# A mixture-of-experts list put in another order on chip: items ranked by rows, wide and narrow ones in turn

**Trace summary.** The page is one execution under the profiler, slowest core; times in us unless marked ns, Lnnn a source line. Parts: engine busy times, 40 slices in busy tenths (PEclk is TensorE's granted clock), DMA queues, the critical chain, the costliest instruction groups (busy, mean ns, idle before and its releaser), DMA issues.

```text
span 1582.3 us, 29140 instructions
## 1 busy us (share of the span) xinstructions
PE 1451.6 (92%) x10620; PEld 804.0 (51%) x10621; DVE 481.4 (30%) x1227; ACT 425.0 (27%) x668; POOL 301.6 (19%) x202
## 2 busy tenths in 40 slices
PE   5999998999997899999989999999999999889997
PEld 5999886688796333333433443343334433223442
DVE  5296366400124313212222222223222222212221
ACT  5433446322222122121122222122222212121222
POOL 5453254455511010010000001000100000100001
PEclk9999999899997899999999999999999999989999
DMA  7223112223428899999999999999999999999996
GB/s 209 83 80 107 54 54 67 73 93 101 166 74 346 319 352 393 407 401 413 400 393 392 388 371 387 399 397 401 402 400 396 385 387 400 402 398 397 398 393 224
DMA packets 122152, 470.68 MB, mean 297 GB/s; under 512 B 12614, under 2 KB 47954, under 8 KB 89288
## 3 DMA queue, kind: packets, MB, share of 16 engines
q1 hardware_dynamic: 113688, 452.97, 73.1%
q0 software_dynamic: 7392, 17.27, 4.6%
q10 hardware_dynamic: 1040, 0.00, 0.0%
HBM read 459.11 MB, written 17.96 MB: 302 GB/s over the span
## 4 chain that ended last, share of the span: by engine, by line
PE 62%; DMA 22%; DVE 9%; issue 4%; ACT 2%; POOL 1%; POOLq 1%; ACTq 0%; SPq 0%; DVEq 0%
PE bank L1623 21%; DMA ring<-in_w_gate_up 13%; PE bank L1651 10%; PE bank L1336 7%; PE bank L1337 6%; PE bank L1338 6%; DMA y_acc<-work,idx 5%; PE bank L1658 4%; DMA work<-hf_rows,idx_next 3%; PE bank L1636 2%; PE bank L1595 1%; DVE work L1266 1%; PE bank L1567 1%; PE bank L1419 1%; PE bank L1633 1%
## 5 line engine op out<-in xcount | busy, mean ns | idle before, releaser
L1623 PE MATMUL bank<-ring,work 128*32 128x512 f32 (+2 forms) x3968 | 592.7, 602 | 35.9 <-DMA ring<-in_w_gate_up 20.7
L1623 PEld LDWEIGHTS bank<-ring,work 128*32 128x32 f32 (+2 forms) x3968 | 171.8, 119 | 395.4 <-issue 345.8
L1651 PE MATMUL bank<-ring,work 128*32 128x256 f32 (+1 forms) x2160 | 166.9, 456 | 12.2 <-DVE work L1286 8.0
L891 ACT COPY work<-bank 128x512 f32<-128x512 f32 x64 | 37.5, 586 | 483.4 <-PE bank L1623 483.4
L1251 DVE COPY sc<-sc 128x2 f32<-128x2 f32 x32 | 5.4, 169 | 435.7 <-POOLq L657 435.7
L1658 PE MATMUL bank<-ring,work 128*64 128x512 f32 (+1 forms) x544 | 137.5, 612 | 0.0
L1651 PEld LDWEIGHTS bank<-ring,work 128*32 128x32 f32 x2160 | 89.6, 111 | 85.5 <-issue 30.4
L1336 PE MATMUL bank<-buf_s,h_high 128*128 128x256 f32 x384 | 113.1, 295 | 5.2 <-ACT ring L714 2.5
L1337 PE MATMUL bank<-buf_s,h_high 128*128 128x256 f32 x384 | 110.6, 288 | 0.0
L1338 PE MATMUL bank<-buf_s,h_low 128*128 128x256 f32 x384 | 110.4, 287 | 0.0
L648 POOL DMA_INDIRECT y_acc<-work,idx x16 | 23.4, 1460 | 414.4 <-issue 414.4
(11 more groups left out here) (301 smaller groups left out, 1946.4 us busy)
## 6 DMA issues: line engine op xcount, KB each, us to landing
ring<-in_w_gate_up SPq DMA_DIRECT2D x256, 1024.0 KB, 19.2
ring<-in_w_down SPq DMA_DIRECT2D x128, 1024.0 KB, 19.6
ring<-in_w_in SPq DMA_DIRECT2D x23, 1024.0 KB, 5.1
work<-in_x SPq DMA_DIRECT2D x8, 512.0 KB, 6.5
ring<-in_w_out SPq DMA_DIRECT2D x4, 1024.0 KB, 4.9
ring<-in_w_branch_b SPq DMA_DIRECT2D x4, 768.0 KB, 4.3
ring<-in_w_branch_a SPq DMA_DIRECT2D x4, 768.0 KB, 4.3
hf_rows<-work SPq DMA_DIRECT2D x4, 512.0 KB, 9.3
```

The lines of the kernel that those rows point to most:

```text
L891: ae.copy(gu_tok[:, r, :], bank[:, r, :]).then_inc(gu_out_a, 1)
L1623: ins = pe.matmul(bank[rows, b, :], xgT[:, k, slots], ring[:, k, cols * BW:(cols + 1) * BW], start=(k == 0), stop=(k == KD - 1))
L1651: ins = pe.matmul(y_bank[c * QW:(c + 1) * QW, to:to + n], act[:, j, tile * QW:(tile + 1) * QW], ring[:, s, at + col:at + col + n], start=( ...
```

**Old kernel.**

| | before |
|---|---|
| median of 3 runs | 1585.5 us (1583.24 to 1586.66) |
| profiled execution | 1584.0 us, span 1582.3 us |
| mean granted TensorE clock | 0.969 of full speed |
| PE (TensorE matmul) busy | 1451.6 us, 92% of the span |
| PEld (weight loads) busy | 804.0 us, 51% |
| DVE (VectorE) / ACT (ScalarE) / POOL (GpSimd) busy | 481.4 / 425.0 / 301.6 us |
| loads of expert weights | 256 + 128 transfers of 1024 KB |
| HBM read / written | 459.11 MB / 17.96 MB |

**Task.**

```
def moe_block(x, norm2_g, w_router, b_router, w_gate_up, b_gate_up, w_down, b_down):
    logits = (hf @ w_router + b_router).astype(jnp.float32)     # hf: rms_norm(x), 512 x 1024
    top_v, top_e = lax.top_k(logits, TOP_K)                     # 4 of 32
    gates = jax.nn.softmax(top_v, axis=-1)
    ...
    def expert_rows(args):
        xblk, e = args                                          # up to 128 rows of one expert
        gu = xblk @ w_gate_up[e] + b_gate_up[e]
        gate, up = gu[:, :D_EXPERT], gu[:, D_EXPERT:]
        gate = jnp.minimum(gate, SWIGLU_LIMIT)
        up = jnp.clip(up, -SWIGLU_LIMIT, SWIGLU_LIMIT)
        act = (up + 1.0) * (gate * jax.nn.sigmoid(SWIGLU_ALPHA * gate))
        return act @ w_down[e] + b_down[e]
    ...
    return x + (sum over a token's experts of gate weight * expert row)
```

**Change tried.** GpSimd's computation of the swap goes. VectorE makes one key for each item: 64 times its rows, plus 2^17 for item 0, minus its own number so that no two are equal, and minus 2^18 for numbers at or past the count. TensorE spreads the keys to all partitions by a product with ones; each item's rank is the count of keys above its own. Then ranks in the first half go to the even positions and ranks in the second half to the odd ones (for an odd count, shifted by one but for item 0), so that the item with the fewest rows stands last. `order` takes the place of `swap` in the product that lays the list out.

```diff
             count = ends[:, E - 1:E]   (was: cmpn, max, cmpe, reduce for the smallest item)
+            half, odd, jump, key_add, key = (tiny[:, c:c + 1] for c in (7, 8, 9, 10, 11))
+            step(ve.tensor_scalar(half, count, 0.5, -0.25, ALU.mult, ALU.add))
+            step(ve.tensor_scalar(key_add, pcol[:, 0:1], count, -2.0 * FIRST, ALU.is_ge, ALU.mult))
+            step(ve.tensor_scalar(half, half, ROUND, None, ALU.add))
+            step(ve.tensor_tensor(key_add, key_add, pcol[:, 3:4], ALU.add))
+            step(ve.tensor_scalar(half, half, -ROUND, None, ALU.add))
+            ve.tensor_scalar(jump, half, -2.0, 1.0, ALU.mult, ALU.add)
+            step(ve.scalar_tensor_tensor(out=odd, in0=half, scalar=-2.0, in1=count, op0=ALU.mult, op1=ALU.add))
+            step(ve.tensor_tensor(odd, odd, pcol[:, 4:5], ALU.mult))
...
+            step(ve.scalar_tensor_tensor(out=key, in0=tiny[:, 3:4], scalar=float(MI), in1=key_add,
+                                         op0=ALU.mult, op1=ALU.add))
+            ve.tensor_scalar(keys, ident[:, 0:MI], key, None, ALU.mult).then_inc(key_ready, 1)
...
+            rank, behind, at = (tiny[:, c:c + 1] for c in (12, 14, 15))
+            ve.wait_ge(key_spread, 1)
+            step(ve.tensor_scalar(order, bank[:, 5, 0:MI], -0.5, key, ALU.add, ALU.is_gt))
+            step(ve.tensor_reduce(rank, order, AX_X, ALU.add))
+            ve.tensor_scalar(behind, rank, 2.0, count, ALU.mult, ALU.is_ge)
+            step(ve.scalar_tensor_tensor(out=at, in0=rank, scalar=2.0, in1=odd, op0=ALU.mult, op1=ALU.subtract))
+            step(ve.scalar_tensor_tensor(out=at, in0=behind, scalar=jump, in1=at, op0=ALU.mult, op1=ALU.add))
+            ve.tensor_scalar(order, slots_iota[:, 0:MI], at, None, ALU.is_equal).then_inc(meta_ready, 1)
...
-            pe.wait_ge(swap_ready, 1)
+            pe.wait_ge(key_ready, 1)
+            pe.matmul(bank[:, 5, 0:MI], ones[:, :], keys, start=True, stop=True).then_inc(key_spread, 1)
             pe.wait_ge(meta_ready, 1)
             for c in range(4):
-                ins = pe.matmul(bank[0:1, 6, c * MI:(c + 1) * MI], meta[:, c:c + 1], swap, start=True, stop=True)
+                ins = pe.matmul(bank[0:1, 6, c * MI:(c + 1) * MI], meta[:, c:c + 1], order, start=True, stop=True)
```

More of the change, by code:

```diff
@@ L77, in hybrid_layer @@
     NEG = -1e30
+    FIRST = 2.0 ** 17
     SCALE = float(HD) ** -0.5
@@ L172, in hybrid_layer @@
         dist = pt[:, 0:P].bitcast(I32)
+        MI = 64
         slots_iota, slots_twice = pt[:, 0:T], pt[:, T:T + P]
-        minus_e = pt[:, T + P:T + P + E]
-        swap = pt[:, T + P + E:T + P + E + 64]
-        swaps = pt[:, T + P + 96:T + P + 104]
+        order = pt[:, T + P:T + P + MI]
+        keys = pt[:, T + P + MI:T + 2 * P]
         halves = pt[:, T + 2 * P:T + 3 * P]
@@ L206, in hybrid_layer @@
         iota_e = sb("iota_e", [P, E])
-        pcol = sb("pcol", [P, 3])
+        pcol = sb("pcol", [P, 5])
         tiny = sb("tiny", [P, 16])
-        MI = 64
         meta_i = sb("meta_i", [1, 4 * MI], I32)[:, :]
@@ L241, in hybrid_layer @@
         pair_sum = scf[:, 1408:1408 + 2 * TT * E].rearrange("p (t k e) -> p t k e", t=TT, k=2)
-        meta_sum = scf[:, 1664:1664 + 8]
         bank = ctx.enter_context(nc.psum_tensor("bank", [P, 8, 512], F32))
@@ L305, in hybrid_layer @@
         gu_out_a, gu_out_b, gu_t = sem("gate_up_out_a"), sem("gate_up_out_b"), sem("gate_up_transposed")
-        ends_ready, swap_ready = sem("ends_ready"), sem("swap_ready")
+        key_ready, key_spread = sem("key_ready"), sem("key_spread")
         gates_ready, gatesT_t, gatesT_e, bsum_done, bsum_read, bias_added = (
@@ L594, in _ @@
                       allow_small_or_imprecise_dtypes=True)
-            pool.iota(minus_e, pattern=[[-1, E]], base=0, channel_multiplier=0,
-                      allow_small_or_imprecise_dtypes=True)
+            step(pool.iota(pcol[:, 3:4], pattern=[[1, 1]], base=0, channel_multiplier=-1,
+                           allow_small_or_imprecise_dtypes=True))
+            step(pool.memset(pcol[:, 4:5], 1.0))
+            pool.memset(pcol[0:1, 3:4], FIRST)
+            pool.memset(pcol[0:1, 4:5], 0.0)
             pool.iota(aux[:, :, :, 0], pattern=[[P, TT], [0, E]], base=1, channel_multiplier=1,
                       allow_small_or_imprecise_dtypes=True).then_inc(consts2, 1)
-            pool.wait_ge(consts2, 1)
-            pool.memset(minus_e[:, 0:1], NEG).then_inc(consts2, 1)
             pool.wait_ge(out_done, len(OUT_ORDER))
@@ L610, in _ @@
                                     bounds_check=T - 1, oob_is_err=False).then_inc(x_gathered, 16)
[L612 to L620, removed]
             pool.wait_ge(meta_loaded, 1)
@@ L1162, in _ @@
             step(ve.reciprocal(gsum, gsum))
-            ve.wait_ge(consts2, 2)
+            ve.wait_ge(consts2, 1)
             ve.tensor_tensor(aux[:, :, :, 1], masked, gsum.unsqueeze(2).to_broadcast([P, TT, E]),
@@ L1183, in _ @@
             step(ve.tensor_tensor_scan(ends, nblk, nblk, 0.0, ALU.add, ALU.bypass))
[L1185 to L1189, removed]
+            count = ends[:, E - 1:E]
+            half, odd, jump, key_add, key = (tiny[:, c:c + 1] for c in (7, 8, 9, 10, 11))
[7 more added lines that the diff above has]
+            step(ve.tensor_tensor(odd, odd, pcol[:, 4:5], ALU.mult))
             step_v = Steps(ve, dve_moe)
@@ L1216, in _ @@
                                          op0=ALU.mult, op1=ALU.add))
-            ve.tensor_copy(meta[:, 3:4], ends[:, E - 1:E]).then_inc(meta_ready, 1)
+            step(ve.tensor_copy(meta[:, 3:4], count))
+            rank, behind, at = (tiny[:, c:c + 1] for c in (12, 14, 15))
[6 more added lines that the diff above has]
+            ve.tensor_scalar(order, slots_iota[:, 0:MI], at, None, ALU.is_equal).then_inc(meta_ready, 1)
             ve.wait_ge(metarow_done, 1)
```

**Estimate beforehand.** The prediction took TensorE (wide items) and weight transfers (narrow items) to bound the loop in turns; alternating them gives 1585.5 - 10 (steady transfers) - 16 (end) + 1 (preparation) = 1560.5 us, predicted as 1560 us, between 1548 and 1575.

**Outcome.** Run time went up by 0.62%.

| | before | after |
|---|---|---|
| median, 8 runs each | 1586.74 us | 1596.39 us |
| profiled execution, span | 1584.0, 1582.3 us | 1594.56, 1592.5 us |
| list laid out for the engines | 510.1 us | 512.7 us |
| first product of item 1 | 558.71 us | 560.55 us |
| first product of item 31, the last | 1547.17 us | 1558.37 us |

The ratio to before is 1.0062 (95% interval 1.0040 to 1.0084): 0.6% slower. Of the 10.2 us between the two spans the 30 items from the first product of item 1 to that of item 31 hold 9.4 us: 988.5 us before, 997.8 us after. The mean granted TensorE clock was 0.969 before and 0.972 after, so the clock as a whole isn't what made the difference.

The account below looks back on a forecast made before the run.

Parts of the forecast that it names:

- A narrow item costs TensorE 27.2 us: Loop, TensorE: narrow items take 27.8 and 26.5 us with weights there; alternating, a pair costs 36.6 + 27.2 = 63.8 us.
- Transfers need about 65 us a pair: Loop, weight loads, gathers and adds: at about 400 GB/s an item takes about 32.5 us, a pair about 65 us.
- A steady 400 GB/s saves 10 us: Loop, sixteenth to thirty-ninth slices: they average 396 GB/s; at a steady 400 their 949 us shrink by 10 us.
- The end saves 16 us: Last item: its 25 us of TensorE work, formerly after nearly all transfers, now overlaps them; 16 us net saved.
- The preparation costs 1 us: Before the loop: a product and about five dependent VectorE operations replace GpSimd's chain, costing about 1 us.
- The way to slower that was named: Loop: ring passes no surplus to narrow items, each takes 31.5 us, a pair 68.1, time 1620 us; slower given 0.05.

**Why the prediction was wrong.**

The main cause of the outcome: in the alternating list every narrow item stands between two wide ones, and there it is held by a chain of two transfers. The add of the previous wide item's rows to HBM (9.2 us) must land before the gather of the next wide item's rows (8.9 us) is issued. (Items are narrow with up to 64 rows, class 1 with up to 96 and class 2 above; only one is class 2.) The narrow items went from 28.3 us to 29.4 us on average, 15 of them 15 us. Those of class 1 went from 37.0 to 36.6 us, since a narrow item follows each (the gap between items and the transposes for the next rows are shorter) and their small waits for weights went too: 14 of them give 6 us back. That is +9.4 us in the loop; with 1.8 us that it began later and 1.0 us less behind it this makes the 10.2 us between the two profiled spans. The medians differ by 9.7 us (1586.7 to 1596.4 us, ratio 1.0062, interval 1.0040 to 1.0084). With the gather no longer behind the add, all work kept, the alternating list took 1582.9 us, 0.9954 of before, and the old list with the same edit 0.9955: without the chain the two orders don't differ. With the whole new preparation but the old list the time was that of before (0.9993).

Point by point:

- **A narrow item costs TensorE 27.2 us, the mean of 27.8 and 26.5 us read in the trace before, and a pair 63.8 us.** This step failed. The two items that were read stood beside a wide one on one side only. The first followed a wide item and held the wait for VectorE behind the add; the second preceded a wide item and held the wait for the gather. Their rows in the kernel before:

```profile
971.22 1.09 PE L1633 MATMUL bank<-ident,work 128*128 128x128 f32 x4 [2.05 <-DVEq L1295]
972.24 3.95 PE L1623 MATMUL bank<-ring,work 128*64 128x512 f32 x12
...
1006.60 0.87 PE L1595 MATMUL bank<-ident,work 96*128 96x96 f32 x8 [2.20 <-DMA work<-hf_rows,idx_next]
```

Behind its wait the first item also ran 12 products in 3.95 us that took 2.79 us in the second. Between two wide items both waits come: 29.4 us on average, and 65.9 us a pair over the last 14 pairs. The kernel before already held two narrow items that stood so, in places 8 and 22, and they took 29.5 and 29.2 us. The average of the two that were read was taken as the work of a narrow item; it was neither that (24.3 us, when chain and weights were both relieved) nor its time in the new order.
- **Transfers need about 65 us a pair.** Too low by about 1 us. With the chain freed the later pairs took 66.2 us at 397 GB/s, which makes 26.3 MB, where 26.0 MB at 400 GB/s were put in. The kernel before took 65.9 us a pair over its loop, class 2 item included. So the transfers left next to no room for a gain in the steady part.
- **A steady 400 GB/s saves 10 us.** It didn't come. The weak stretch before, 374 GB/s in 890 to 956 us, went, as forecast (398 after). But the class 2 item came to stand in place 2 with the ring full, and 560 to 692 us fell from 397 to 362 GB/s. With that item in place 30 the stretch had 395 GB/s and the time stayed at 1597.5 us: with the chain in place, a better fed ring didn't shorten the whole.
- **The end saves 16 us.** This step failed too. It took the last item to begin with an empty ring, so that its work would hide behind its own loads. Item 30 is wide in both lists, takes longer than its transfers and refills the ring: the transfers ran at about 400 GB/s until 6 us into the last item in both (until 1553 us before, 1564 us after) and then fell to 266 and 239 GB/s. The last item took TensorE 25.1 us before and 24.8 us after, and from its start to the end of the span it was 35.1 and 34.1 us. The gain was 1 us.
- **The preparation costs 1 us.** Right in kind. From the first operation on the logits to the list it was 16.8 us before (493.26 to 510.08) and 17.2 us after (495.43 to 512.67). The list stood 2.6 us later, but 2.2 us of that lie ahead of these operations. With the whole new preparation but the old list the kernel took 0.9993 of before (0.9968 to 1.0018), which can't tell 1 us from nothing.
- **The way to slower that was named**, a ring that passes no surplus on, didn't happen: after the change TensorE has no recorded wait for gate and up weights in the loop, where it had 20.7 us, and the narrow items took 29.4 us and not 31.5 us.

So both walls of the loop, the chain and the transfers, stand at 66 us a pair. Leaving out an eighth of the weight loads gave 0.9847 of before, freeing the chain 0.9954, both together 0.9550. An order of items can only shift work between items. It removes neither the bytes nor the add and gather, and it moved the chain to where it hurts most, into the shortest items.

What stays open: why the alternating list, once freed, isn't faster than the list of before with the same edit (0.9954 and 0.9955). Its first stretch ran at 370 GB/s with the class 2 item in place 2, which by an estimate from 397 GB/s would be worth about 9 us; a freed kernel with that item elsewhere wasn't tried. Open too is how much of the chain's cost is the lower clock behind its waits: in the profiled execution of the change an estimated 12 us of slow products stand behind waits, but no run kept the waits and the clock apart. When both the chain and an eighth of the loads were taken away, no narrow item had such products.

**What to carry to other kernels.**

Before items of a loop are put in another order, write down for each kind of item its time beside each kind of neighbour: transfers that an item leaves to the next one (its store, the next one's gather) are paid in the neighbour, and a short item between two long ones pays for both. The trace before may already hold an item that stands so, as here in places 8 and 22, and its time is then the one to add up with. Then compare all walls of the new steady state, not only the one that the order relieves. When two stand at the same height, neither a better order nor the removal of one shows what is there to be had; only taking both away does.

**What the runs showed of the hardware.**

A small transfer is slow amid large ones. Two gathers of the kernel before, both of the 64-row form, both 80 packets, and the traffic beside them. The first was issued at 936.25 us in a run of wide items, with the weights mostly at rest; the second at 1099.4 us in a run of narrow ones. The rows give all packets in the time of the gather, those of its own queue (packets, MB, share of 16 engines), and its time to landing in us:

```profile
DMA packets 179, 0.80 MB, mean 187 GB/s; under 512 B 62, under 2 KB 62, under 8 KB 100
q0 software_dynamic: 80, 0.16, 12.4%
work<-hf_rows,idx_next POOLq DMA_INDIRECT x1, 4.2
```

```profile
DMA packets 450, 2.88 MB, mean 389 GB/s; under 512 B 77, under 2 KB 77, under 8 KB 120
q0 software_dynamic: 80, 0.18, 7.7%
work<-hf_rows,idx_next POOLq DMA_INDIRECT x1, 7.4
```

The same form took 4.2 us with 187 GB/s in all and 7.4 us with 389 GB/s; a class 1 item's gather took 8.9 us. The Trainium skill, page "DMA: Bandwidth & Descriptors", section "Queues, rings and completion order", says that each DMA engine goes round the queues that have work, a packet at a time. The two gathers agree with that in kind; no run here shows the engines taking turns.

A wait of TensorE can cost more than its length. After waits of 1.4 and 2.4 us in one narrow item its last 16 products took 6.15 us at a granted clock of 0.61 (791 to 797 us after); after waits of 1.7 and 2.8 us in another they took 3.65 us at 1.00. What decides between the two, the runs here don't show.

With the DMA share at 1.01 to 1.02, the rate over stretches of 330 and 462 us lay between 394 and 400 GB/s in both orders. In 1022 to 1484 us it was 396 GB/s in the alternating list that has no recorded wait for weights, and 397 GB/s in the freed one that has many. A full DMA share alone therefore didn't tell whether the transfers or the chain held the loop. The list of TensorE's waits did.
